# A decoder trunk on eight cores: fp32 matmuls instead of split fp32r matmuls in the stages that work on 128 tokens

### Which function is being tuned?

```
# attention layer (window 128, 16 query heads, 4 key heads, head dim 64)
qkv = x @ w_qkv + b_qkv            # 1024 x 1536: 8 column tiles of q, 4 of k and v
... rope, scores of a block of 128 against itself and the block before, softmax with a sink ...
h   = o @ w_o + b_o                # 1024 x 1024
x   = x + rmsnorm(h, g1)
# feed-forward (both layers)
h   = rmsnorm(x, g2) @ w_gate_up   # 1024 x 5632
h   = (silu(gate) * up) @ w_down   # 2816 x 1024
x   = x + rmsnorm(h, g3)
```

### Which lines change?

From tile 78 (N_SPLIT) on, weights and activations are no longer split. PE multiplies the float32 tile as it was loaded by the float32 activation with one fp32 matmul of 128 columns per block (`whole`). c_round, c_lo and POOL's splits end at tile 78, the splits of the normed tokens, of the hidden product and of the attention output go, and the sums of two halves become plain reads or copies. The memory of the hi and lo tiles becomes eight more slots (craw), so that 16 tiles (RAW) can be loaded ahead: load n from 94 on waits until PE has used tile n - 16, loads 86 to 93 until PE has used all 78 split tiles. Some semaphores of earlier loads are used again for the new slots.

```diff
+N_SPLIT = SEQ.index(("qkv", 0))
+RAW = 2 * RING
...
+        craw = keep(s_x, "craw", [P, RAW - RING, T])
...
-        pool_splits = [k.startswith("down") or (k == "qkv" and t in (1, 3, 5, 7)) or (k == "ao" and t < 3) for k, t in SEQ]
+        pool_splits = [k == "down0" for k, t in SEQ]
...
+        def raw_slot(n):
+            q_ = (n - N_SPLIT) % RAW
+            return (N_SPLIT + q_) % RING if q_ < RING else q_
+        def raw_tile(n):
+            s = raw_slot(n)
+            return ring[:, s, :] if s < RING else craw[:, s - RING, :]
+        def wait_raw_tile(eng, n):
+            s = raw_slot(n)
+            before = -(-(N_SPLIT - s) // RING) if s < RING else (1, 1, 1, 1, NR, NR, NR, 1)[s - RING]
+            eng.wait_ge(cw_in[s], 16 * (before + (n - N_SPLIT) // RAW + 1))
...
@@ sync: loads
-                if n >= RING:
+                if RING <= n < N_SPLIT + RING:
                     wait_split(sp, n - RING)
+                elif n >= N_SPLIT + RAW:
+                    sp.wait_ge(cw_used, n - RAW + 1)
+                elif n >= RING:
+                    sp.wait_ge(cw_used, N_SPLIT)
...
@@ tensor
-            def paired(o, n, kt, b_both, b_hi, first):
-                mm(o, c_hi_tile(n)[:, k0:k0 + P], b_both, first)
-                return mm(o[:, 0:OWN], c_lo_tile(n)[:, k0:k0 + P], b_hi, False)
+            def whole(o, n, kt, b, first):
+                return mm(o, raw_tile(n)[:, kt * P:kt * P + P], b, first)
...
-                                    wait_n(i, kt)
+                                    if L == 0:
+                                        wait_n(i, kt)
+                                    else:
+                                        pe.wait_ge(n_ready, KT * i + kt + 1)
...
-                        pe.wait_ge(hid_r, FT * L + f)
+                        if L == 0:
+                            pe.wait_ge(hid_r, f)
+                        else:
+                            pe.wait_ge(up_r, FT + f)
...
@@ gpsimd
-            splits("qkv")
-            splits("ao")
...
-            splits("down1")
...
@@ scalar
             def c_round(n):
-                if n >= NC_TILES:
+                if n >= N_SPLIT:
                     return
...
-                for kt in range(KT):
+                for kt in range(KT) if i < 2 else ():
                     act.wait_ge(n_ready, KT * i + kt + 1)
                     act.activation(xhl[:, kt, 0, lo:hi], xn[:, kt, lo:hi], ACT.Copy).then_inc(nhi_ready, 1)
...
-            for t in range(KT):
-                c_round(n + t)
...
@@ vector
             def c_lo(n):
-                if n >= NC_TILES or pool_splits[n]:
+                if n >= N_SPLIT or pool_splits[n]:
                     return
...
-                            two_parts(sg[:, f % 2, 0:w], o[:, 0:2 * w]).then_inc(gsum_r, 1)
...
-                            own.link(two_parts(hid[:, f % 2, 0:w], o[:, 0:2 * w]))
-                            dve.wait_ge(sg_r, FT * L + f + 1)
-                            dve.tensor_tensor(hid[:, f % 2, 0:w], sg[:, f % 2, 0:w], hid[:, f % 2, 0:w], ALU.mult).then_inc(up_r, 1)
...
+                        dve.tensor_tensor(hid[:, f % 2, 0:w], sg[:, f % 2, 0:w], o[:, 0:w], ALU.mult).then_inc(up_r, 1)
...
-                        dve.tensor_reduce(y[:, m:m + 2, OWN:NA], banks(4 + m // 2).rearrange("p (m a b) -> p m b a", m=2, a=2),
-                                          AX_X, ALU.add).then_inc(y_out, 2)
+                        dve.tensor_copy(y[:, m:m + 2, OWN:NA], banks(4 + m // 2)[:, 0:NA].rearrange("p (m a) -> p m a", m=2)).then_inc(y_out, 2)
...
-                    own.link(dve.tensor_scalar(raw[:, l % 2, 0:OWN], o[:, 0:OWN], par_col(BQKV + l - 4), None, ALU.add))
-                    dve.tensor_tensor(raw[:, l % 2, 0:OWN], raw[:, l % 2, 0:OWN], o[:, OWN:NA], ALU.add).then_inc(qraw_r, 1)
+                    dve.tensor_scalar(raw[:, l % 2, 0:OWN], o[:, 0:OWN], par_col(BQKV + l - 4), None, ALU.add).then_inc(qraw_r, 1)
...
-            boundary(2)
-            c_lo(n + 2)
-            c_lo(n + 3)
+            boundary(2)
```

More of the change, by code:

```diff
@@ L256, in build_program @@
         st = keep(s_c, "st", [P, NKV, 6, 4])
-        ohl = keep(s_c, "ohl", [P, KT, 2, OWN], F32R)
+        osb = keep(s_c, "osb", [P, KT, OWN])
         s_c.close()
@@ L264, in build_program @@
         SP_K, SP_V, SP_W, SP_A = range(4)
-        c_in, l2_in, rst_in, bank_full = sem("const_loaded"), sem("loras_loaded"), sem("rst_loaded"), sem("sum_bank_full")
+        c_in, l2_in, rst_in, bank_full = sem("const_loaded"), sem("loras_loaded"), sem("rst_then_raw15_loaded"), sem("sum_bank_full")
         sq_half = sem("two_squares_added")
-        x_own, x_rest = sem("x_own_loaded"), [sem(f"x_rest{i}_loaded") for i in range(4)]
+        x_own, x_rest = sem("x_own_loaded"), [sem(f"x_rest{i}_then_raw{RING + i}_loaded") for i in range(4)]
         w_dma = [sem("w_loaded0"), sem("w_loaded1")]
@@ L299, in build_program @@
             "y_copied", "y_centred", "y_square", "y_var", "y_rstd", "y_normed", "y_turned", "y_turned_copied", "gate_full", "z_ready", "z_hi", "z_split"))
-        cw_in = [sem(f"ring{i}_loaded") for i in range(RING)]
+        cw_in = [sem(f"ring{i}_loaded") for i in range(RING)] + x_rest + [k_in, sw_in, sa_in, rst_in]
         cw_hi, cw_lo, cw_lo_p, cw_used = sem("cw_hi_ready"), sem("cw_lo_ready"), sem("cw_lo_pool_ready"), sem("cw_tile_used")
@@ L432, in build_program @@
         WO_PER_SLOT, WO_BEFORE_TURN = 4, 40
-        N_AO = SEQ.index(("ao", 0))
-        EARLY = {n: n - first for first in (0, N_AO) for n in range(first, first + WBUF)}
+        EARLY = {n: n for n in range(WBUF)}
         def c_hi_tile(n):
@@ L1032, in ffn @@
                     if f >= 1:
[L1033 to L1034 removed]
+                        wait_weights(n_c)
+                        if L == 0:
+                            pe.wait_ge(hid_r, f)
+                        else:
+                            pe.wait_ge(up_r, FT + f)
                         if f == 1:
@@ L1038, in ffn @@
                         for m in range(KT):
-                            o = banks(4 + m // 2)[:, (m % 2) * NA:(m % 2) * NA + NA]
+                            w = NA if L == 0 else OWN
+                            o = banks(4 + m // 2)[:, (m % 2) * w:(m % 2) * w + w]
                             if L == 0:
@@ L1396, in c_round @@
                 act.wait_ge(cw_in[n % RING], 16 * (n // RING + 1))
-                if n in EARLY and n >= N_AO:
-                    act.wait_ge(cw_used, N_AO)
-                elif n - WBUF in EARLY and n >= N_AO:
-                    act.wait_ge(cw_used, n - 2 * WBUF + 1)
-                elif n >= 2 * WBUF:
+                if n >= 2 * WBUF:
                     act.wait_ge(cw_used, n - WBUF + 1)
@@ L1882, in boundary @@
                     dve.tensor_tensor(xn[:, kt, lo:hi], xn[:, kt, lo:hi], rs[:, 1, lo:hi], ALU.mult).then_inc(n_ready, 1)
-                    if kt >= 2 and kt % 2 == 0:
+                    if i < 2 and kt >= 2 and kt % 2 == 0:
                         rest(kt - 2)
-                rest(KT - 2)
+                if i < 2:
+                    rest(KT - 2)
             n = KT
@@ L2000, in _ @@
                     denominators(it + 1)
-                if it >= 1:
-                    for t in (3, 4) if it == 1 else (it + 3,):
-                        c_lo(n + t)
-                    o_lo(it - 1)
-            o_lo(NKV - 1)
-            c_lo(n + KT - 1)
             for t in range(KT):
```

92 lines of the change are left out of this document (41 added, 51 removed).

### What does the profiler show before the change?

The page is one execution under the profiler, slowest core; times in us unless marked ns, Lnnn a source line. Parts: engine busy times, 40 slices in busy tenths (PEclk is TensorE's granted clock), DMA queues, the critical chain, the costliest instruction groups (busy, mean ns, idle before and its releaser), DMA issues.

```text
span 1424.3 us, 29783 instructions; the slowest of 8 cores (1413.1 to 1424.3 us)
## 1 busy us (share of the span) xinstructions
PE 1234.4 (87%) x11820; PEld 999.6 (70%) x11820; DVE 891.5 (63%) x1452; ACT 779.5 (55%) x2073; POOL 462.1 (32%) x391
## 2 busy tenths in 40 slices
PE   1867999998788888898888888999999998798886
PEld 1755666686566666666666666789999977588886
DVE  2898103323666667666767675366566577778887
ACT  2554223323777777777777777244444445454553
POOL 1375112412343434333333331213222224323333
PEclk9889999999999999999999999999999999899998
DMA  7210433412011100001110030325555533337771
GB/s 195 89 59 21 172 133 119 155 75 89 31 31 32 32 32 32 31 32 33 42 34 33 26 140 17 104 73 172 184 185 185 181 101 123 114 120 233 231 238 52
DMA packets 45175, 141.71 MB, mean 99 GB/s; under 512 B 4784, under 2 KB 6960, under 8 KB 45040
## 3 DMA queue, kind: packets, MB, share of 16 engines
q1 hardware_dynamic: 39504, 119.82, 26.5%
q0 software_dynamic: 5248, 19.34, 3.5%
q10 hardware_dynamic: 288, 0.66, 0.2%
HBM read 122.49 MB, written 17.30 MB: 98 GB/s over the span
## 4 chain that ended last, share of the span: by engine, by line
PE 51%; ACT 20%; DVE 20%; issue 5%; DMA 2%; POOL 2%; DVEq 0%; ACTq 0%; POOLq 0%
PE ps L679 50%; ACT Xb L1286 7%; DVE hid L1915 4%; DVE cwl L1802 3%; ACT Btk L1286 2%; ACT Ktk L1286 2%; DVE xl L1617 2%; ACT cwh L1403 2%; DVE xs L1629 2%; DMA h<-xT 1%; ACT T L1366 1%; DVE h L1606 1%; ACT rhs_sb L1324 1%; POOL xl L532 1%; PE ps L774 1%
## 5 line engine op out<-in xcount | busy, mean ns | idle before, releaser
L679 PE MATMUL ps<-xhl,cwh 128*128 128x256 f32 x1184 | 241.5, 303 | 3.2 <-POOL xhl L653 2.3
L1403 ACT ACTIVATE cwh<-ring 128x1024 fp32r<-128x1024 f32 x152 | 157.7, 1051 | 109.0 <-PE ps L679 108.8
L679 PEld LDWEIGHTS ps<-xhl,cwh 128*128 128x128 f32 x1184 | 198.2, 191 | 5.8 <-POOL xhl L653 3.4
L679 PE MATMUL ps<-xhl,cwl 128*128 128x128 f32 (+1 forms) x800 | 201.1, 251 | 0.0
L660 POOL TENSOR_TENSOR cwl<-ring,cwh 128x1024 fp32r<-128x1024 f32 x48 | 115.9, 2415 | 230.1 <-ACT cwh L1403 230.1
L1802 DVE TENSOR_TENSOR cwl<-ring,cwh 128x1024 fp32r<-128x1024 f32 x104 | 131.4, 1265 | 57.5 <-ACT cwh L1403 54.5
L1702 DVE STREAM_TRANSPOSE XTb<-ps 64x256 f32<-64x256 f32 x256 | 114.6, 448 | 64.2 <-PE ps L679 59.4
L679 PEld LDWEIGHTS ps<-xhl,cwl 128*128 128x128 f32 x800 | 153.3, 192 | 0.0
L1286 ACT ACTIVATE Xb<-ps 64x128 f32<-64x128 f32 x512 | 138.0, 269 | 20.0 <-DVE XTb L1702 15.0
L679 PE MATMUL ps<-XTb,Mh 128*64 128x128 f32 x1280 | 106.5, 285 | 39.8 <-ACT Xb L1286 35.5
L1582 DVE TENSOR_TENSOR wl<-wst,wh 128x1024 fp32r<-128x1024 f32 x27 | 37.3, 1382 | 149.1 <-ACT wh L1178 149.1
(11 more groups left out here) (254 smaller groups left out, 2692.9 us busy)
## 6 DMA issues: line engine op xcount, KB each, us to landing
ring<-wt SPq DMA_DIRECT2D x160, 512.0 KB, 4.3
rkv_scratch<-ost POOLq DMA_DIRECT2D x32, 512.0 KB, 2.9
wst<-wt SPq DMA_DIRECT2D x27, 512.0 KB, 3.5
T<-rkv_scratch SPq DMA_DIRECT2D x32, 256.0 KB, 3.5
kin<-rkv_scratch SPq DMA_DIRECT2D x16, 256.0 KB, 3.0
vin<-rkv_scratch SPq DMA_DIRECT2D x16, 256.0 KB, 4.6
h<-xT SPq DMA_DIRECT2D x4, 767.0 KB, 23.6
h<-xT SPq DMA_DIRECT2D x1, 1028.0 KB, 19.4
```

The lines of the kernel that those rows point to most:

```text
L679: return pe.matmul(o, a, b, start=start, stop=stop, skip_group_check=True)
L1403: act.activation(c_hi_tile(n), ring[:, n % RING, :], ACT.Copy).then_inc(cw_hi, 1)
```

### How long did it take before?

| | |
|---|---|
| median of three runs | 1423.48 us |
| span of the profiled execution, slowest core (4) | 1424.3 us |
| spans of the eight cores | 1413.1 to 1424.3 us |
| busy: PE, DVE, ACT, POOL | 87%, 63%, 55%, 32% |
| mean granted clock of the eight cores | 0.970 to 0.978 |
| weight tiles through the ring | 160 of 512.0 KB, 4.3 us from issue to landing |

### What was expected?

Weight splitting and POOL's stall of DVE bound the second feed-forward. Gains 28.6+2.0+6.0+3.2+0.5+2.5+2.5 = 45.3 us off 1424.3, less 0.8, give 1378 us; own range 1372 to 1384, with rivals 1369 to 1397.

### Faster or slower?

Faster: a run takes 3.0% less time than it did.

| | before | changed |
|---|---|---|
| median on the same chip | 1424.81 us (1422.81 to 1426.4) | 1399.28 us of four runs (1379.15 to 1437.88) |
| ratio | | 0.9696, 95% interval 0.9668 to 0.9725 |
| profiled run, span of the slowest core | 1424.3 us (core 4) | 1377.4 us (core 7), run 1379.15 |
| spans of the eight cores | 1413.1 to 1424.3 us | 1369.5 to 1377.4 us |

Two of the four runs of the changed kernel (1415.1 and 1437.88) had one die at a lower mean clock (0.93 to 0.95 and 0.90, where the other cores had 0.97 to 0.98), and the ratio compares the other two. 0.9696 of 1424.81 is 1381.5 us. The forecast was 1378.

The account below looks back on a forecast made before the run.

Parts of the forecast that it names:

- Second feed-forward: Second feed-forward stage: 65 tiles after the first at 1.79 us, 116.4 instead of 145.0 us; gain 28.6 us.
- the bound that I had read from twelve records (0.120): Upper bound for fp32 matmul records on PE: 0.120 us each, 1.92 per tile; feed-forward gain then 20.2 us.
- Rival (c): Slower than before: each fp32 matmul record waits for its weight load, 3.06 us per tile, 1480 us in all; chance 0.02.
- DMA: Weight loads in the second feed-forward cost nothing, hidden by PE's 1.79 us per tile; at 200 GB/s, 15 us more.
- Rival (a): The weight stream binds the second feed-forward; at 200 GB/s the kernel takes 1393 us; chance 0.07.
- Rope: Last three rope operations in the attention take 0.29 us each without POOL's splits beside them; gain 6.0 us.
- Softmax tail: End of the attention's softmax: POOL's last normalisation starts 2.3 us earlier and takes 1.90 instead of 2.79; gain 3.2 us.
- rival (d): Attention: another wait (ACT's key copies, PE's lower clock) replaces removed stalls; 5 of 11.2 us come, 1384 us; chance 0.11.
- Q projections and output projection: Attention: Q projections lose PE's idle time, 2.0 us (bounds 0 and 2.4); output projection gains 0.5 us.
- Boundary: Entry to second feed-forward: 1.2 us from earlier scaling, 1.3 at the first gate tile with keep_clock late next; 2.5 us.
- End: Kernel end: copies replacing reductions save 0.6 to 1.0 us, final sums at the upper clock 1.5; 2.5 us together.
- rival (b): PE slower: 0.120 us per record costs 10 us, plus one lower clock window (3 us) in output projection; 1391; chance 0.15.

Follow-up runs that it names:

- Experiment 2: Kernel before, with DVE instead of POOL making lo splits of the second feed-forward's down tiles and four query tiles: 0.9812 of the kernel before, feed-forward 123.58 us.
- experiment 6: Changed kernel multiplying only two of eight blocks of each second feed-forward gate and up tile, all tiles still loaded: that stage takes 83.6 to 86.1 us.
- experiment 9: Changed kernel without its third keep_clock group, with small keep_clock groups in the attention and the last normalisation on DVE: 0.9708 beside 0.9731 of the changed kernel.
- Experiment 8: Changed kernel without the eight keep_clock matmuls at the boundary to the second feed-forward: 0.9766 beside 0.9775; second gate tile after 10.59 us instead of 12.53.
- the two repeats: Changed kernel run again on a second and a third chip: 0.9775 and 0.9731 of the kernel before.
- experiment 7: Changed kernel on two more chips, 0.9775 and 0.9731 of the kernel before; on the latter also the kernel before with DVE making POOL's splits, 0.981.
- experiments 3 and 5: 3: eight-slot fp32 kernel still making unread splits, feed-forward 130.1 to 132.5 us on cores 4 to 7; 5: changed kernel plus POOL subtraction per turn, 122.1 to 122.3.

### Why the prediction came out right, and where it didn't

**Second feed-forward.** Forecast 65 tiles at 1.79 us, 116.4; measured 116.0 (117.81 less the first tile), against 145.0. The price of 0.112 per record held to 0.001, and the bound that I had read from twelve records (0.120) did not come where the clock was 1.00. Rival (c), records that wait for their weight load, fell with it. (The 22 turns of 6.80, 149.6 us, are 1.1 more than the whole stage of 148.46; the sum does not use them.)

The Trainium skill (FP8 and Floating Point Precision, TensorE Precision Notes) gives true fp32 four passes. The prediction's reading, in which each costs half of a pair, fell too: a matmul takes 0.224 us, not 0.45. The four passes themselves agree with the trace. Timeline of PE before, fp32r matmuls of 256 columns at a clock of 1.00, core 4:

```profile
1184.37 0.28 PE L679 MATMUL ps<-xhl,cwh 128*128 128x256 f32 x1
1184.48 0.28 PE L679 MATMUL ps<-xhl,cwl 128*128 128x256 f32 x1
1184.60 0.40 PE L679 MATMUL ps<-xhl,cwh 128*128 128x256 f32 x2
1184.84 0.28 PE L679 MATMUL ps<-xhl,cwl 128*128 128x256 f32 x1
```

Four steps lead from 1184.37 to 1184.84: 0.12 each, 0.06 per 128 columns, and 0.224 is nearly four times that.

**Why it gained.** The sum was right, the weights in it need care. The prediction named "the splitting of weights and the stall" together. Experiment 2 parts them: POOL's share of the splits, and with it the stall, is 24.9 of 30.7 us. The change has two halves, fp32 and 16 slots; the first gives the other 5.8 (1.5 of them in the first gate tile), the second nothing. Of the whole kernel's time that one line gives 0.981, and the change 0.973 on the same chip.

**DMA.** That it is hidden held: 295 GB/s at 0.87 while loads run (the prediction's list of signs had 270, though its own demand was 293), no wait of PE. The other rate needed, 226 GB/s, is the 227 of the whole stretch. Rival (a) didn't come, and experiment 6 shows how near it is.

**Rope.** Forecast 6.0, measured 5.1. All three operations fell to 0.29, as said. But in the changed kernel DVE comes to the last group before PE has, and waits. Timeline of DVE, core 7:

```profile
1201.85 0.29 DVE L1960 SCALAR_TENSOR_TENSOR rot<-ps,ca 128x128 f32<-128x128 f32 x1 [0.89 <-PE ps L701]
1202.17 0.29 DVE L1961 TENSOR_TENSOR raw<-raw,ca 128x128 f32<-128x128 f32 x1
1202.50 0.29 DVE L1962 SCALAR_TENSOR_TENSOR q<-raw,rot 128x128 f32<-128x128 f32 x1
```

The 0.89 of waiting is the difference. The term took each operation's shortening at full value and had nothing late next.

**Softmax tail.** Forecast 3.2; measured 2.1 between the two slowest cores, and 2.9 between the means of eight (24.0 and 21.1). The fourth normalisation lasts 1.89, as said, from 1217.97 to 1219.86. Yet its transposes on PE start only at 1220.94, 1.08 us later, because PE is behind: the values of the second round (1.97) and the transposes of the third (1.86) ran at the lower clock, as the timeline of experiment 9 shows. That is the wait that rival (d) had named, "PE at the lower clock"; of the 6.2 us that it would have taken away here 1.1 came.

**Q projections and output projection.** 3.15 for 2.0, above the upper bound of 2.4. The gaps on PE are all gone, and from the first to the last matmul of the tiles it is 18.61 before and 15.74 after, 2.87 less; the prediction had counted PE's idle time (1.7), which leaves out that the modelled ends of matmuls reach into a gap. The other 0.28 is the addition of two halves (L1963, 0.29) that stood ahead of the first scores. The output projection gave 0.4 for 0.5.

**Boundary.** 1.2 to the first gate matmul as said, and keep_clock late next as said: its records run from 1246.84 for 3.62 us, and gate starts at 1250.30. Experiment 8 confirms it by taking the group away (1.9 us). To the second gate tile it is 15.20 before and 12.53 after, 2.7 for the 2.5 forecast.

**End.** Forecast 2.5, measured 1.7. The clock did rise, and the sums of the earlier trace rows last 1.97 us instead of 3.62; the reductions, 2.48 for four on this core before, became copies of 1.76. Timelines of DVE and PE, core 7:

```profile
1367.15 1.76 DVE L1944 COPY y<-ps 128x256 f32<-128x256 f32 x4 [2.01 <-PE ps L701]
...
1368.22 1.97 PE L701 MATMUL ps<-sq,cb 128*128 128x128 f32 x16
```

Both terms have the size that they were given (1.65 for 1.5, 0.72 for 0.6 to 1.0), but the sums start at 1368.22 while the copies still run, to 1368.91. They lie beside each other, and I had added them: only the longer is on the path.

**The sum.** That it came within 1.2 us of 45.3 is in part luck: rope, softmax tail, output projection, first gate matmul and end fell short by 3.1 us together, the q projections and the feed-forward went over by 1.9.

**What wasn't in it.** That a stage with PE full of fp32 matmuls can be granted less clock than with fp32r pairs. A lower clock stood in rival (b), but in the output projection, which took 15.40 us on 21 of the 24 cores of three profiles and 16.5 to 16.8 on the others. In the two repeats it costs the slowest core 10 us in the feed-forward, and their ratios are worth about 1391 and 1386 us, inside the range but outside the forecast's own. That the first measurement met 1.00 on all eight cores is luck as well.

What remains open: what makes the clock of a die fall there. On core 1 of the second chip it came back for good when the loads ended; on core 1 of the third it went between 0.81 and 1.00 up to 1300 and was 1.00 from 1320 on with loads at 296 GB/s. Loads alone aren't it. Matmuls of type fp32 (experiment 7), work on the other engines beside them (experiments 3 and 5) and the chip all bear on it; no run tells how.

### What carries over to other kernels?

When a helper engine shares a bottleneck engine's work, compare the duration of the bottleneck's small operations with and without it beside them: here the help was worth less than its stall, and one line gave four fifths of the main gain. Price a new matmul form from the step between starts of the same form elsewhere in the trace, and ask of every term what is late next; the terms that fell short (rope, softmax tail, end) did so for want of that. Measure a change that fills TensorE on more than one chip.
